# The order of the small heads' pair products in a bidirectional scan

**Trace summary.** One profiled execution on the slowest core, in us unless ns is written; L12 is line 12 of the kernel. 1 busy time (PEld: TensorE's weight loads), 2 busy tenths in 40 slices (PEclk: granted clock), 3 DMA queues, 4 the chain that ended last, 5 costly groups with the idle time before them and its releaser, 6 DMA issues. The chain is left out here.

```text
span 4111.7 us, 74086 instructions
## 1 busy us (share of the span) xinstructions
PE 3848.5 (94%) x31096; PEld 3274.5 (80%) x31096; DVE 2130.3 (52%) x3226; ACT 1300.7 (32%) x2303; POOL 897.4 (22%) x473
## 2 busy tenths in 40 slices
PE   7999886999999978999999997899979899999998
PEld 6888864888888867888888886788868788888887
DVE  5643256776777775443333346466643344333335
ACT  4321264444444444111111114255543211111112
POOL 1121065111111123111111112133322211111113
PEclk9999977999999989999999997999999999999999
DMA  4222387122222142011101113000022101110112
GB/s 122 91 77 82 112 289 258 64 78 70 64 90 69 44 175 98 31 41 41 39 32 41 41 41 113 8 7 7 1 77 93 50 32 41 41 39 33 41 41 103
DMA packets 205478, 289.17 MB, mean 70 GB/s; under 512 B 31216, under 2 KB 148144, under 8 KB 205248
## 3 DMA queue, kind: packets, MB, share of 16 engines
q1 hardware_dynamic: 205248, 285.82, 21.0%
HBM read 207.80 MB, written 77.99 MB: 70 GB/s over the span
## 5 line engine op out<-in xcount | busy, mean ns | idle before, releaser
L846 DVE TENSOR_TENSOR top_acc<-top_acc,ffn_down 128x512 f32<-128x512 f32 x600 | 412.1, 687 | 358.7 <-PE ffn_down L111 358.0
L109 PE MATMUL ffn_up<-hT_ffn_high,ffn_w_high 128*128 128x512 f32 (+1 forms) x1536 | 544.0, 354 | 4.9 <-DVE hT_ffn_low L808 4.9
L111 PE MATMUL ffn_up<-hT_ffn_high,ffn_w_low 128*128 128x512 f32 (+1 forms) x1536 | 544.0, 354 | 0.0
L110 PE MATMUL ffn_up<-hT_ffn_low,ffn_w_high 128*128 128x512 f32 (+1 forms) x1536 | 543.7, 354 | 0.0
L109 PE MATMUL ffn_down<-ffn_w_high,ffn_f_high 128*128 128x512 f32 x1280 | 498.6, 390 | 0.0
L110 PE MATMUL ffn_down<-ffn_w_low,ffn_f_high 128*128 128x512 f32 x1280 | 498.3, 389 | 0.0
L111 PE MATMUL ffn_down<-ffn_w_high,ffn_f_low 128*128 128x512 f32 x1280 | 497.9, 389 | 0.0
L835 DVE TENSOR_TENSOR ffn_square<-ffn_relu 128x512 f32<-128x512 f32 (+1 forms) x192 | 146.8, 764 | 640.8 <-ACT ffn_relu L761 640.8
L109 PEld LDWEIGHTS ffn_up<-hT_ffn_high,ffn_w_high 128*128 128x128 f32 x1536 | 290.5, 189 | 46.3 <-issue 5.3
L110 PEld LDWEIGHTS ffn_up<-hT_ffn_low,ffn_w_high 128*128 128x128 f32 x1536 | 290.5, 189 | 41.0
L111 PEld LDWEIGHTS ffn_up<-hT_ffn_high,ffn_w_low 128*128 128x128 f32 x1536 | 290.5, 189 | 40.0
(11 more groups left out here) (476 smaller groups left out, 8025.4 us busy)
## 6 DMA issues: line engine op xcount, KB each, us to landing
up_w_raw<-in_w_ff SPq DMA_DIRECT2D x64, 1024.0 KB, 5.1
s_tm_both<-prepare_tb SPq DMA_DIRECT2D x20, 512.0 KB, 7.2
s_fm_dir<-prepare_fd SPq DMA_DIRECT2D x20, 512.0 KB, 5.8
scan_tb<-s_tm_both SPq DMA_DIRECT2D x20, 512.0 KB, 4.0
scan_fb<-s_fm_both SPq DMA_DIRECT2D x20, 512.0 KB, 4.9
scan_fd<-s_fm_dir SPq DMA_DIRECT2D x20, 512.0 KB, 5.2
up_w_raw<-s_x SPq DMA_DIRECT2D x20, 512.0 KB, 4.8
top_acc<-in_w_in_even SPq DMA_DIRECT2D x18, 512.0 KB, 5.4
```

The costliest lines, as they stand in the source:

```text
L109: pe.matmul(out, stationary[0], moving[0], start=start, stop=False)
L110: pe.matmul(out, stationary[0], moving[1], start=False, stop=False)
L111: return pe.matmul(out, stationary[1], moving[0], start=False, stop=stop)
L846: dve.tensor_tensor(a, a, out_of(u), ALU.add).then_inc(added, 1)
```

**Old kernel.**

- profiled execution: 4113.53 us, span 4111.7 us
- TensorE busy in the span: 3848.5 us (94%)
- VectorE busy in the span: 2130.3 us (52%)
- ScalarE busy in the span: 1300.7 us (32%)
- stretch 735 to 1459 us (most of the scan): TensorE 680.25, VectorE 528.07, ScalarE 315.13 of 724 us, granted clock 1.00
- part of a turn, 1032 to 1044 us: TensorE 11.25, VectorE 11.77, ScalarE 7.69 of 12 us

**Reference program.**

```python
def rwkv7_scan(r, w, k, v, a_vec, b_vec, reverse):
    ...
    def step(S, inp):
        r_t, w_t, k_t, v_t, a_t, b_t = inp
        Sa = jnp.einsum('bhvk,bhk->bhv', S, a_t)
        S = S * w_t[:, :, None, :] + Sa[..., None] * b_t[:, :, None, :] + v_t[..., None] * k_t[:, :, None, :]
        return S, jnp.einsum('bhvk,bhk->bhv', S, r_t)

    _, o = lax.scan(step, jnp.zeros((B, H, N, N), jnp.float32), xs, reverse=reverse)
...
    o_fwd = rwkv7_scan(heads(r), heads(decay[:, :, 0]), heads(k_dir[:, :, 0]), heads(v),
                       heads(-kk), heads(kk * a[:, :, 0]), False)
    o_bwd = rwkv7_scan(heads(r), heads(decay[:, :, 1]), heads(k_dir[:, :, 1]), heads(v),
                       heads(-kk), heads(kk * a[:, :, 1]), True)
    y = o_fwd + o_bwd
```

**Patch.** TensorE's list issues the B products of both directions one right behind the other for each half of the heads (products 0 and 1, then 2 and 3), and so ahead of the level products and turns that stood between them. The first two K products become the two directions of one half, and both stand ahead of the turn of the first inverse. `K_ORDER` also serves the last two K products and VectorE's masks; the banks, the waits of each product and the work of all engines stay.

```diff
     B_ORDER = ((0, 0), (1, 0), (0, 1), (1, 1))
-    K_ORDER = ((0, 0), (0, 1), (1, 0), (1, 1))
+    K_ORDER = ((0, 0), (1, 0), (0, 1), (1, 1))
...
                 gy(i, 0, 4)
                 b_pairs(i, 0)
+                b_pairs(i, 1)
                 gz(i, 0, 4)
                 pe.wait_ge(s["b_rows"], 2 * i + 2)
                 turn(i, 2, 1, BT)
-                b_pairs(i, 1)
                 gy(i, 0, 5)
                 b_pairs(i, 2)
+                b_pairs(i, 3)
                 pe.wait_ge(s["k_rows"], 2 * i + 2)
                 turn(i, 3, 1, KT)
                 gz(i, 0, 5)
-                b_pairs(i, 3)
                 pe.wait_ge(s["b_masked"], 4 * i + 3)
                 pe.wait_ge(s["b_pairs_used"], 4 * i + 3)
                 pairs(4, KT, "k_pairs", *K_ORDER[0])
-                pe.wait_ge(s["gx_joined"], (LAST - 1) * i + LAST - 1)
-                first(i, 1)
                 pe.wait_ge(s["b_masked"], 4 * i + 4)
                 pe.wait_ge(s["b_pairs_used"], 4 * i + 4)
                 pairs(6, KT, "k_pairs", *K_ORDER[1])
+                pe.wait_ge(s["gx_joined"], (LAST - 1) * i + LAST - 1)
+                first(i, 1)
                 first(i, 2)
                 pe.wait_ge(s["turned_out"], 4 * i + 4)
                 y(i, 0)
```

**Estimate beforehand.** VectorE was taken to set the pace where the change acts, fed in order by TensorE. Delays of 1.5, 1.1 and 0.9 us sum to 3.5 us a turn, less 0.3, over ten turns: 32 us, or 4146 us; range 4126 to 4157 us.

**Effect.** Run time went up by 0.87%.

The kernel takes 4149.51 us after the change (median; 4147.15 to 4150.75), against 4114.87 us before (four runs, 4106.44 to 4116.89): 34.6 us more, ratio 1.0087 (95% interval 1.007 to 1.0105, which is 29 to 43 us).

What follows compares the result with a forecast made beforehand.

Steps and rivals of the forecast that it cites:

- three joins that were named: VectorE's join after the backward rows, the large heads' last join, the small heads' first; delays 1.5, 1.1, 0.9 us.
- The first delay: Second B product waits for backward rows ahead of the large heads' level product; VectorE's join slips about 1.5 us a turn.
- The second delay: Fourth B product waits for its bank until VectorE's second mask; before the large heads' last join VectorE idles about 1.1 us.
- The third delay: Second K product waits for the last mask, the first inverse's turn behind it; small heads' next level 0.9 us later.
- overlap and slack: Deduction from the 3.5 us a turn for overlap at the seams and for slack: 0.3 us a turn.
- The way to the other side: Waits are met early enough that three seams each save about 0.3 us by overlap; 4105 us; chance of faster 0.06.

**Why the prediction was right.**

The main cause: each of the three moves puts a product that must wait for VectorE ahead of work that did not have to, in TensorE's list, where nothing behind the wait starts before it is met, and that work lies on the path on which VectorE is waiting. Moved alone, the second B product made the undisturbed turn 1.37 us longer, the fourth B product 1.34 us, and the K part 1.03 us; the sum, 3.74 us, is what the whole change costs a turn (78.45 against 74.68 us, 3.77 us). Ten such turns are 37.7 us; the kernel took 34.6 us more (4149.51 against 4114.87 us), with an interval of 29 to 43 us. By times the three parts alone have ratios of 1.0031, 1.0036 and 1.0023, together 0.90%, against 0.87% for the whole. So the delays add, and no slack is shared between them.

- The forecast was 4146 us, slower, from three delays of 1.5, 1.1 and 0.9 us a turn. In the trace VectorE's idle time grew by 1.39, 1.26 and 1.04 us at the three joins that were named. Each term came out within 0.2 us: the first was 0.11 us too high, the others 0.16 and 0.14 us too low.
- The first delay was said to come from the backward rows, which are ready only just before the join. With the change TensorE idles 0.40 us for those rows, and in one turn of the changed kernel the large heads' level product starts at 1046.36, although its last input, a ScalarE copy, was ready at about 1045.2; in the kernel before it started right after that copy. The Trainium skill, "TensorE: Matmul & The Clock Gate", section "The mechanism", says that matmuls start and end strictly in the order of the program. The trace agrees for the wait: the level product was ready about 1.1 us before it started, and no part of it passed the pair product while that one waited. It does not agree for each instruction: the level's first one is recorded at 1046.36, ahead of four of the pair product (1046.37 and 1046.58) that stand before it in the list.
- The second delay was said to come from the banks, which VectorE's second mask frees. With the fourth product moved alone TensorE stood 1.00 us for that mask, and VectorE then 1.27 us for the last level behind it. The wait goes round: TensorE waits for VectorE, and VectorE runs out of work before TensorE has caught up.
- The third delay was said to come from the last mask, with the turn of the first inverse and its copy now behind it. Its own working put the next level at 1041.8 instead of 1041.0, which is 0.8 us and not the 0.9 us that went into the sum; 1.04 us came. The path is the one that was named: in the same turn the second K product starts at 1056.56, right behind the mask, ScalarE's copy of the turned inverse ends at 1058.79, and the next level starts at 1058.89. With the K part alone TensorE stood 1.04 us ahead of the K product, and the small heads' first join waited 1.39 us in place of 0.34 us. The table of the order by itself changed nothing (ratio 1.0003, 0.9993 to 1.0012): it is the place in the list that costs.
- One step was wrong: 0.3 us a turn was taken off for overlap and slack, so that 3.2 us a turn were left. In the changed kernel the two products of a pair do not overlap, since the waits hold them 0.40, 1.00 and 1.58 us apart, and no slack took anything up: an undisturbed turn grew by 3.77 us. That the forecast lies only 3.5 us below the measured time is in part luck. The difference came out at 34.6 us and not at ten times 3.77 us, and in the profiled pair that is because the execution before happened to have about 2.4 us more of stray waits elsewhere in its turns, and because the first turn lost only 0.8 us to the first delay (its wait ahead of the fifth join was 0.88 us before already). The interval of the measured difference, 29 to 43 us, cannot tell 32 us from 37.7 us.
- The way to the other side, overlap of the two directions, was real in size and out of reach in place. With the first two products side by side and no wait between them, they took 1.64 us in place of 2.18 us. But even that kernel was not faster (ratio 1.0011, 1.0000 to 1.0021; 0.54 us a turn longer), because the time saved is TensorE's, and in this stretch VectorE runs back to back and only waited longer for its first mask. Whether another order could turn the saving into time was not tried.

**What to carry to other kernels.**

Before work is moved up in an in-order list, look up when its waits are met: a wait that another engine meets late holds up what stands behind it, and costs time where the engine that is short of time runs out of work meanwhile (a wait of 0.65 us here did not). Read the price from the next instruction of the engine that is short of time, here VectorE, and count on each such delay to add up until an idle gap of that engine is shown to take it. A gain on the array, such as the 0.5 us here, is worth something only where TensorE is what the others wait for.

**What the runs showed that was not expected.**

Two pair products of opposite directions gain about 0.5 us when they run with no wait between them: 32 instructions in 1.64 us, against 1.09 us for 16 alone. In a forward product the long instructions (256 columns) all write one half of the partitions and the short ones (128) the other half, and in a backward product it is the other way round; that the halves then fill each other's gaps would explain it. The single instructions in the trace fit this: the first product's last short one starts at 801.22 us and its last two long ones at 801.45 and 801.51, while the first long ones of the second product, on the other half, start at 801.30 and 801.33 already. It was not tested apart, since no run puts two products of one direction side by side with no wait between them. The Trainium skill, "TensorEngine Tiling (Array Packing)", section "Key Properties", says that tiles of the array run independently and in parallel; the trace agrees in so far as 16 instructions of 0.27 to 0.43 us each, over 5 us in all, end within 1.09 us.
